# Modulation weights used as plain float32 stationary tiles, the opening re-ordered, and four modulation groups moved to the second chunk stage

### What is the reference?

```python
    s_lat = jax.nn.silu(c)[:, None, :]
    s_ctx = jax.nn.silu(c_ctx)[None, None, :]
...
        mod_l = jnp.split(s_lat @ w_mod[i] + b_mod[i], 6, axis=-1)
        mod_c = jnp.split(s_ctx @ w_mod[i] + b_mod[i], 6, axis=-1)
        h_lat = modulate(rms_norm(x_lat, norm1_g[i]), mod_l[0], mod_l[1])
        h_ctx = modulate(rms_norm(x_ctx, norm1_g[i]), mod_c[0], mod_c[1])
            y_ctx, y_lat = gdn_mixer(h_ctx, h_lat, not last, gdn_w_in[j], gdn_conv_w[j], gdn_a_log[j],
                                     gdn_dt_bias[j], gdn_norm_g[j], gdn_w_out[j])
...
        x_lat = x_lat + mod_l[2] * y_lat
        h_lat = modulate(rms_norm(x_lat, norm2_g[i]), mod_l[3], mod_l[4])
        x_lat = x_lat + mod_l[5] * conv_glu(h_lat, ffn_w_in[i], ffn_conv_w[i], ffn_conv_b[i], ffn_w_out[i])
```

### What does the change do?

The modulation weights are no longer split. Each 128x128 piece of a raw block is the stationary operand of one plain float32 matmul, and the unsplit vectors (svec, two columns) move; the result falls directly into columns, so the copy, the turn and their buffers go. Blocks of modulation weights are marked plain, and the feeds of ScalarE and VectorE skip them. The opening loads a small first part of the constants and x ahead of all weights, adds the squares on VectorE rather than in pairs on GpSimd, and leaves the context's normalisation to chunk stage 0. Groups 4 to 7 come in chunk stage 0 (after projections 0, 2, 4 and 6), groups 8 to 11 in chunk stage 1 (after projections 0 to 3). The 8-slot ring of raw blocks is kept for the first 32 blocks rather than 48. The decay computation moves later by one projection.

```diff
-EARLY = 48
+EARLY = 32
+MOD_CHUNKS = ({0: 4, 2: 5, 4: 6, 6: 7}, {c: 8 + c for c in range(4)})
+FIRST = 130
...
     def act_feed(self, *group, ahead=1):
...
+            if b in self.plain:
+                continue
...
+    def take_plain(self, key, n):
+
+        if self.off + n > BL or self.blk not in self.plain:
+            self.next_block()
+            self.plain.add(self.blk)
+            self.pe.wait_ge(self.arrived(self.blk))
+        w = self.raw[self.slot(self.blk)][:, self.off:self.off + n]
+        self.plan.append((self.blk, self.off, key, n))
+        self.off += n
+        return w
...
-        pe.wait_ge(self.act.at("shi"), self.dve.at("slo"))
+        pe.wait_ge(self.dve.at("svec"))
         for k in ks:
-            hi, lo = self.take(self.mod_key(g, k), 512)
-            pe.mm(b[0:4, :], self.shl[:, k, :], hi, k == 0, False)
-            pe.mm(b[0:4, :], self.shl[:, k, :], lo, False, k == 7)
+            w = self.take_plain(self.mod_key(g, k), 512)
+            for c in range(4):
+                pe.mm(b[:, 2 * c:2 * c + 2], w[:, c * 128:c * 128 + 128], self.svec[:, k, :], k == 0 and c == 0, k == 7, skip=True)
...
     def pe_start(self):
         K, pe = self, self.pe
-        lat, ctx = ("lat",), ("ctx",)
+        lat = ("lat",)
         K.pe_mod(2)
+        pe.wait_ge(K.loaded("first"))
+        K.pe_sums(lat, [K.HSQ[:, 0, :]], 4, lambda k: K.dve.at("sqs", 7))
         K.pe_mod(3, range(4))
-        K.pe_mod_turn(2, K.mrow)
+        K.pe_spread(lat, 4)
         K.pe_mod(3, range(4, 8))
-        pe.wait_ge(K.loaded("consts"))
-        K.pe_sums(lat, [K.HSQ[:, k, :] for k in range(0, 8, 2)], 4, lambda k: K.pool.at("sq2", *lat, k))
-        K.pe_mod(0, range(4))
-        K.pe_mod_turn(3, K.mrow)
-        K.pe_spread(lat, 4)
-        K.pe_mod(0, range(4, 8))
-        K.pe_sums(ctx, [K.CSQ[:, k, :] for k in range(0, 8, 2)], 2, lambda k: K.pool.at("sq2", *ctx, k))
-        K.pe_mod(1, range(4))
-        K.pe_mod_turn(0, K.mrow)
-        K.pe_spread(ctx, 2)
-        K.pe_mod(1, range(4, 8))
-        K.pe_mod_turn(1, K.mrow)
+        K.pe_mod(0)
+        K.pe_mod(1)
         pe.mark("end", "norm1")
...
     def mod_step(self, hg, c):
 
-        return (4 + c if hg == 0 and c < 8 else None), (3 + c if hg == 0 and 1 <= c < 9 else None)
+        return MOD_CHUNKS[hg].get(c), MOD_CHUNKS[hg].get(c - 1)
...
                 new, old = K.mod_step(hg, c)
-                if old is not None:
-                    K.pe_mod_turn(old, K.mrow2)
                 if new is not None:
                     K.pe_mod(new)
                 c += 1
+                if (hg, kind, i) == (0, "q", 1):
+                    K.pe_sums(("ctx",), [K.CSQ[:, k, :] for k in range(0, 8, 2)], 2, lambda k: K.pool.at("sq2", "ctx", k))
...
         K.load("vecs", K.VEC, d["vecs"])
-        for b in range(NRAW):
+        K.load("first", K.CON[:, 0:FIRST], d["consts"][:, 0:FIRST])
+        K.load("x", K.x, d["xT"])
+        for b in range(NWIDE):
             K.sp_issue(b)
-        K.load("x", K.x, d["xT"])
-        for b in range(NRAW, NWIDE):
-            K.sp_issue(b)
-        K.load("consts", K.CON, d["consts"])
-        K.load("ctx", K.CT, d["ctxT"])
```

More of the change, by code:

```diff
@@ L42, in const_table @@
     add("ones", np.ones((128, 1)))
+    add("mhalf", np.full((128, 1), -0.5))
     pair = (r // 64) == (c // 64)
@@ L64, in const_table @@
     add("half2", np.stack([i < 64, i >= 64], 1))
-    add("both2", np.stack([(i < 4) & (i % 2 == v) for v in range(2)], 1))
-    add("mhalf", np.full((128, 1), -0.5))
     return cols, np.concatenate(parts, 1)
@@ L388, in __init__ @@
         self.s_load = {n: S(f"s_load_{n}") for n in
-                       ("vecs", "consts", "ctx", "x", "levels", "x2_0", "x2_1", "x2_2", "x2_3", "buckets", "lines", "bias", "mem0",
+                       ("vecs", "first", "consts", "ctx", "x", "levels", "x2_0", "x2_1", "x2_2", "x2_3", "buckets", "lines", "bias", "mem0",
                         "mem1", "out")}
@@ L396, in __init__ @@
         self.wd = self.line = None
-        self.block_of, self.nblk = {}, 0
+        self.block_of, self.nblk, self.plain, self.split, self.place_of = {}, 0, set(), [], {}
         self.layout()
@@ L463, in layout @@
         self.svec = self.sb("svec", m + 144, [128, 8, 2])
-        self.shl = self.sb("shl", m + 160, [128, 8, 4], F32R)
         self.lb = self.sb("lb", m + 192, [128, 2, 2, 2, 8])
@@ L500, in layout @@
         self.barow = self.sb("barow", U + 6456, [32, 768])
-        self.mrow = self.ring("mrow", [self.sb("mrow", W + 12288 + 512 * i, [4, 512]) for i in range(2)])
-        self.mrow2 = self.ring("mrow2", [self.sb("mrow", U + 5432 + 512 * i, [4, 512]) for i in range(2)],
-                               lambda: K.ended("norm1"))
         self.OT = self.sb("ot", X, [128, 4, 2, 512])
@@ L664, in arrived, with feed_until, hi_free @@
         return (self.s_weights[s], 16 * (n + 1))
+    def feed_until(self, group, ahead):
+        b = self.block_of.get(group, 0)
+        for _ in range(ahead):
+            b += 1
+            while b in self.plain:
+                b += 1
+        return min(b, self.nblk - 1)
+    def hi_free(self, b):
+        i = self.place_of[b]
+        return self.pe.at("used", self.split[i - NHI]) if i >= NHI else None
     def act_feed(self, *group, ahead=1):
-        act, pe = self.act, self.pe
-        last = min(self.block_of.get(group, 0) + ahead, self.nblk - 1)
+        act = self.act
+        last = self.feed_until(group, ahead)
@@ L670, in act_feed @@
         while act.fed <= last:
             b = act.fed
[L672 to L675, removed]
             act.fed += 1
+            if b in self.plain:
+                continue
+            act.wait_ge(self.arrived(b), self.hi_free(b))
+            act.cp(self.whi[:, self.place_of[b] % NHI, :], self.raw[self.slot(b)]).then_inc(act("whi", b), 1)
@@ L678, in dve_feed @@
     def dve_feed(self, *group, ahead=1):
         act, dve = self.act, self.dve
-        last = min(self.block_of.get(group, 0) + ahead, self.nblk - 1)
+        last = self.feed_until(group, ahead)
         while dve.fed <= last:
             b = dve.fed
+            dve.fed += 1
+            if b in self.plain:
+                continue
             dve.wait_ge(self.arrived(b), act.at("whi", b))
-            hi = self.whi[:, b % NHI, :].bitcast(F32)
+            hi = self.whi[:, self.place_of[b] % NHI, :].bitcast(F32)
@@ L685, in dve_feed, with next_block @@
             dve.tt(self.wlo[self.slot(b)], self.raw[self.slot(b)], hi, ALU.subtract).then_inc(dve("wlo", b), 1)
-            dve.fed += 1
-    def take(self, key, n):
[L690 to L697, removed]
+    def next_block(self):
+        if self.blk >= 0:
+            self.pe.mark("used", self.blk)
+        self.blk += 1
+        self.off, self.skip = self.skip, 0
@@ L698, in take @@
+    def take(self, key, n):
+        if self.off + n > BL or self.blk in self.plain:
+            self.next_block()
+            self.place_of[self.blk] = len(self.split)
+            self.split.append(self.blk)
+            self.pe.wait_ge(self.act.at("whi", self.blk), self.dve.at("wlo", self.blk))
+        hi = self.whi[:, self.place_of[self.blk] % NHI, self.off:self.off + n]
         lo = self.wlo[self.slot(self.blk)][:, self.off:self.off + n]
@@ L886, in pe_mod @@
             self.block_of["mod", g] = self.blk
[L888 to L904, removed]
+            self.skip = 512 if g == 11 else 0
     def dve_mod(self, g):
         dve = self.dve
-        dve.wait_ge(self.pe.at("modt", g))
-        v = self.ps["modt", g][:, 0:8].rearrange("p (c v) -> p c v", v=2)
+        dve.wait_ge(self.pe.at("mod", g))
+        v = self.ps["mod", g][:, 0:8].rearrange("p (c v) -> p c v", v=2)
         dve.tt(self.modv[:, 4 * g:4 * g + 4, :], v, bcl(self.vec("b_mod")[:, 4 * g:4 * g + 4], 2), ALU.add).then_inc(dve("modv", g), 1)
-        dve.also("ps", "modt", g)
+        dve.also("ps", "mod", g)
     def pe_start(self):
         K, pe = self, self.pe
-        lat, ctx = ("lat",), ("ctx",)
+        lat = ("lat",)
         K.pe_mod(2)
+        pe.wait_ge(K.loaded("first"))
+        K.pe_sums(lat, [K.HSQ[:, 0, :]], 4, lambda k: K.dve.at("sqs", 7))
         K.pe_mod(3, range(4))
-        K.pe_mod_turn(2, K.mrow)
+        K.pe_spread(lat, 4)
         K.pe_mod(3, range(4, 8))
-        pe.wait_ge(K.loaded("consts"))
-        K.pe_sums(lat, [K.HSQ[:, k, :] for k in range(0, 8, 2)], 4, lambda k: K.pool.at("sq2", *lat, k))
-        K.pe_mod(0, range(4))
-        K.pe_mod_turn(3, K.mrow)
-        K.pe_spread(lat, 4)
-        K.pe_mod(0, range(4, 8))
-        K.pe_sums(ctx, [K.CSQ[:, k, :] for k in range(0, 8, 2)], 2, lambda k: K.pool.at("sq2", *ctx, k))
-        K.pe_mod(1, range(4))
-        K.pe_mod_turn(0, K.mrow)
-        K.pe_spread(ctx, 2)
-        K.pe_mod(1, range(4, 8))
-        K.pe_mod_turn(1, K.mrow)
+        K.pe_mod(0)
+        K.pe_mod(1)
         pe.mark("end", "norm1")
@@ L941, in act_start @@
```

(94 more changed lines are left out.)

### Where does the old version spend its time?

How to read it: one execution, slowest core, us unless ns; L and a number is a source line. 1 busy time by engine, 2 the same in 40 slices (tenths; PEclk the granted TensorE clock), 3 DMA queues, 4 the chain that set the end, 5 groups by cost and what they waited for, 6 DMA issues and landing times.

```text
span 3798.2 us, 59716 instructions
## 1 busy us (share of the span) xinstructions
PE 3626.4 (95%) x25058; PEld 2920.6 (77%) x25058; DVE 1927.2 (51%) x2901; ACT 1525.7 (40%) x2602; POOL 862.4 (23%) x847
## 2 busy tenths in 40 slices
PE   6999899999999999989999999999999899999999
PEld 3679779878887667768887888875778688878887
DVE  5666566655355656653344443446565523454343
ACT  5534333333233456643234322234664522343222
POOL 1123323312020324431101111113354211002020
PEclk7999999999999999999999999999999999999999
DMA  6310120133232111112333223220211132322232
GB/s 245 124 45 3 36 55 4 41 102 99 95 100 83 45 56 57 62 39 84 100 100 100 95 94 100 94 72 23 78 62 62 40 98 97 118 82 94 95 99 89
DMA packets 81970, 300.79 MB, mean 79 GB/s; under 512 B 8872, under 2 KB 10024, under 8 KB 81064
## 3 DMA queue, kind: packets, MB, share of 16 engines
q1 hardware_dynamic: 80672, 294.90, 23.4%
q10 hardware_dynamic: 1032, 2.10, 0.5%
HBM read 292.76 MB, written 4.19 MB: 78 GB/s over the span
## 4 chain that ended last, share of the span: by engine, by line
PE 72%; DVE 11%; ACT 6%; issue 5%; POOL 4%; DMA 1%; SPq 0%; DVEq 0%; POOLq 0%; ACTq 0%
PE ps L208 71%; DVE ac L247 2%; DVE wlo L239 2%; DVE he L247 1%; ACT whi L227 1%; PE ps L213 1%; DVE hc L2532 1%; ACT ha L227 1%; POOL p L243 1%; ACT L227 1%; DVE ha L239 1%; DVE ws L247 1%; ACT sg L227 1%; ACT wp L228 1%; DVE sml L2000 1%
## 5 line engine op out<-in xcount | busy, mean ns | idle before, releaser
L239 DVE TENSOR_TENSOR wlo<-wraw,whi 128x1024 fp32r<-128x1024 f32 x537 | 691.5, 1293 | 732.5 <-ACT whi L227 731.7
L208 PE MATMUL ps<-hh,whi 128*128 128x512 f32 x1856 | 737.5, 397 | 7.6 <-ACT p L228 1.9
L208 PE MATMUL ps<-hh,wlo 128*128 128x512 f32 x1856 | 728.7, 393 | 0.0
L208 PE MATMUL ps<-hl,whi 128*128 128x512 f32 x1856 | 728.4, 392 | 0.0
L227 ACT ACTIVATE whi<-wraw 128x1024 fp32r<-128x1024 f32 x537 | 559.6, 1050 | 209.5 <-PE ps L208 169.7
L208 PEld LDWEIGHTS ps<-hh,whi 128*128 128x128 f32 x1856 | 352.1, 190 | 92.1 <-ACT hh L227 6.5
L208 PEld LDWEIGHTS ps<-hh,wlo 128*128 128x128 f32 x1856 | 351.8, 190 | 74.6
L208 PEld LDWEIGHTS ps<-hl,whi 128*128 128x128 f32 x1856 | 352.0, 190 | 71.6
L208 PE MATMUL ps<-u,u 64*64 64x64 f32 (+1 forms) x6016 | 222.1, 225 | 16.5 <-DVE u L239 9.7
L208 PEld LDWEIGHTS ps<-u,u 64*64 64x64 f32 x6016 | 202.7, 134 | 34.7 <-DVE u L239 13.4
L208 PE MATMUL ps<-gh,wlo 128*128 128x512 f32 x528 | 205.4, 389 | 0.0
(11 more groups left out here) (416 smaller groups left out, 6873.4 us busy)
## 6 DMA issues: line engine op xcount, KB each, us to landing
wraw<-weights SPq DMA_DIRECT2D x537, 512.0 KB, 3.3
x<-xT SPq DMA_DIRECT2D x1, 2048.0 KB, 11.9
bias_lines<-ln ACTq DMA_DIRECT2D x1, 2048.0 KB
x<-xT SPq DMA_DIRECT2D x4, 512.0 KB, 5.3
xmf<-memT SPq DMA_DIRECT2D x2, 1024.0 KB, 5.4
out<-x SPq DMA_DIRECT2D x4, 512.0 KB, 2.6
bias<-bias_lines SPq DMA_DIRECT2D x1, 1536.0 KB, 8.0
con<-consts SPq DMA_DIRECT2D x1, 1379.0 KB, 16.6
```

What stands on the lines that cost most here:

```text
L208: self.last, self.open = self.e.matmul(out, lhsT, rhs, start=start, stop=stop, skip_group_check=skip), True
L239: return self.e.tensor_tensor(out, a, b, op)
```

### What were the times without the change?

| | us |
|---|---|
| time, median of 3 executions | 3801.59 (3801.27 to 3805.49) |
| span of the profiled execution | 3798.2 |
| PE busy in the span | 3626.4 (95%) |
| DVE busy | 1927.2 (51%) |
| ACT busy | 1525.7 (40%) |
| POOL busy | 862.4 (23%) |
| PE's share of the chain that ended last | 72% |

### What happened to the run time?

Run time went up by 1.7%.

The changed kernel takes 3868.19 us (median of 4 executions, 3863.28 to 3874.66), the kernel before 3803.54 us (median of 4). The ratio is 1.0173, with a 95% interval of 1.0159 to 1.0187: slower, by 64.7 us. The profiled spans are 3798.2 and 3866.1 us, 67.9 us apart.

The account below looks back on a forecast made before the run. The prediction took TensorE to set the pace in the opening and both chunk stages, with gaps waiting for weight halves. Its terms, +9, +10, +2.5, -3 and +40, were summed as +46, giving 3848 us, range 3789 to 3866.

Parts of the forecast that it names:

- The clock falls inside each group: Modulation groups: narrow matmuls drop the granted clock; some 10 us a group and 2 us for what follows, 12 in all.
- The opening ends near 71 us: Opening: first matmul near 10 us, 256 narrow instructions at low clock 57 us, sums and spread 4 us: +9.
- First chunk stage, 9.5 us longer: First chunk stage: four groups of 12 us replace eight of 4.7, +10; context's sums +2.5; fewer splits -3.
- the relief: First chunk stage: 32 fewer VectorE splits return most of 11.3 us of waits, and some slow stretches: -3.
- Second chunk stage, 40 us longer: Second chunk stage: four groups of 12 us, 48, of which 8 fall into existing gaps: +40.
- The addition: Whole kernel: the terms for the opening and both chunk stages were said to make +46 together, so 3848 us.
- The strongest way to the other side: Clock stays high: opening ends near 46 (-16), first stage gains 16, second loses 23: 3793 us; chance 0.25 for faster.

### Why was the prediction right in direction and wrong in size?

**The main cause.** The change is slower because modulation groups made of two-column matmuls lose TensorE's high clock. Before, a group was 16 matmuls of 512 moving columns and a turn, 4.7 us; after, it is 64 narrow instructions, which would take 6.5 to 7.7 us at the high clock but take some 10 to 14 us as run. With the same raw float32 pieces moving as 504 columns over two-column weights, and the weight traffic unchanged, the granted clock stayed at 1.00 through the groups looked at, a group took 7.8 us, and the time fell by 56.7 us in one step (3854.8 to 3798.1 us, both with the collision below removed; 59.9 us when each is held against the kernel before of its own series), of a loss of 64.7. The second cause is a collision of the groups in the second chunk stage with a 2 MB store: with the store issued behind the groups the kernel took 13.4 us less (3854.8 us). Together they are 70 us, somewhat more than the whole loss; the run with wide matmuls also leaves out the turn of the rows, about 1 us a group, and its vectors hold only the first eighth of their sum. At 3798.1 us, against 3803.3 for the kernel before in the same series, it also shows that with the clock held the change is about even and no gain. Moving the four groups back to the first chunk stage gave nothing more: 3856.7 us, against 3854.8 with the later store alone.

**The forecast was** 3848 us, between 3789 and 3866; measured were 3868.2. The direction and the mechanism of the clock held, the size did not. The step that failed is the term for the second chunk stage: +40 us were put down and 60.6 measured, above all because 17 us of waits for weight blocks behind the store stood at nothing. A slip in adding the terms, of 12.5 us, hid that the forecast belonged higher.

- *The clock falls inside each group.* Right. The granted clock went from 1.00 to 0.50 inside the first group of the first chunk stage, with TensorE busy all the time; the group took 10.6 us, where some 10 were forecast, and the projection behind it began at the slow pace, 0.43 us a matmul instead of 0.23. The forecast read this from the column sums of the kernel before, where 3.9 us of narrow matmuls had brought the clock down.
- *The opening ends near 71 us.* Right: 70.8. The first matmul started at 11.1 us (forecast 10), and 256 narrow instructions went at 0.21 us each, the pace of the low clock.
- *First chunk stage, 9.5 us longer.* Measured 2.8. The price of the groups was about right; the relief was mis-sized. With the 10 us forecast for the groups and 2.5 for the context's sums, the relief must have been about 10 us, where 3 were put down. TensorE's waits for low halves in the stage fell from 11.3 to 3.8 us, with 32 splits fewer on VectorE and ScalarE; that is 7.5 of it, and the rest was not taken apart. With the wide matmuls and the clock held, the stage took 154.1 us, 16.6 less than the 170.7 before.
- *Second chunk stage, 40 us longer.* Measured 60.6. With the store issued later it was 43.7, or 10.9 for each of the four groups; at the 12 us forecast for one, 4 us fell into gaps and not 8. The other 17 are waits for weight blocks behind the store (13.3 and 3.8 us), a term that the sum did not have. The forecast counted TensorE's work alone and never asked how fast a group now consumes blocks: four in 8 to 11 us, out of a ring of four slots, where a projection takes one in 5.5 us or more. With the store out of the way the same ring left no such wait. The kernel before had landings of up to 20 us behind the same store and hid them all.
- *The addition.* The terms written, +9, +10, +2.5, -3 and +40, are 58.5, not the 46 that the text has. Added rightly they give 3860 us. Of the 21.9 us between 46 and the 67.9 of the spans, this slip is 12.5; the terms make the other 9.4: 20.6 too little for the second stage, 0.6 and 6.7 too much for the opening and the first stage, and 3.9 that were gained after the second stage, which no run here explains. So the surplus in the first stage covered a part of the miss in the second, by luck.
- *The strongest way to the other side* named 3793 us for a clock that stays high, with the opening ending near 46 us, the first stage 16 us shorter and the second 23 longer. The run with wide float32 matmuls and the store moved is the nearest to it, by another form of matmul: 50.4 us, 16.6 shorter and 30.7 longer, and 3798.1 us. That the totals are so close is partly luck, as the second stage was 8 us worse than named and the part behind it 5 us shorter than before.

The Trainium skill, "TensorE: Matmul & The Clock Gate", section "What's actually happening", says that the array's clock has a default low state, and that activity releases it, by how busy TensorE has been recently. The two levels agree with this trace, which has stretches of 0.50 and 1.00. A busy PE in the profile was not enough for the high one: in the first group of the first chunk stage PE was busy for 100% of each microsecond and the clock fell all the same, while it stayed at 1.00 through a group of 504 moving columns on two-column weights.

The Trainium skill, "DMA: Bandwidth & Descriptors", section "Rules for kernel authors", says that an outermost dimension below 16, such as a leading broadcast, confines a DMA to at most as many engines. The store's outermost dimension is 8. The trace fits: never more than eight of its packets are under way, and it takes 42.6% of 16 engines' time from 485 to 505 us while the DMA's total is little above 50 GB/s in many slices, and weight blocks land only after up to 21.9 us. That the confinement is the reason was not tried.

### What carries over to other kernels?

Price a matmul form at both clocks, and look in the trace for what the form itself does to the clock; "the same time at full clock" was no equality here, where two forms of some 7.8 us at the high clock ended 57 us apart over twelve groups. In this kernel the vector-by-matrix product was better made with the matrix moving.

When work is moved or made cheaper for the engines that feed it, ask how many blocks in how many microseconds the new place takes and what else is on the DMA queues there; a slow landing that was hidden by a slow consumer comes out when the consumer changes.

### What did the runs show of the hardware that was not expected?

- The clock column says 1.00 for the whole opening of the changed kernel, while 160 narrow instructions in a row took 0.213 us each, the pace that they have at 0.50 in the run with the extra 256-column matmuls (8 in 1.71 us) and not that at 1.00 (8 in 0.95 us). The first record of the clock in this trace starts at 74.9 us, where the matmuls of the first projection quicken from 0.43 to 0.23 us; ahead of it the column has no record to go by. So the column of a stretch at the start of a trace is not to be believed without the pace beside it. The Trainium skill, "TensorE: Matmul & The Clock Gate", section "Seeing it yourself", warns that the trace's records of the clock can be unreliable; here the pace settled it.
- Extra plain float32 matmuls of 256 columns behind every eight narrow instructions did not keep the clock; with them the kernel took 3919.2 us, 51 more than without.
- Where a projection starts in its block was worth 39 us: with all eight late groups in the first chunk stage and starts at the block's beginning the kernel took 3895.4 us, and TensorE waited 27.3 us for low halves from 900 us on; with starts in the block's middle it took 3856.7 us, with 1.9 us of such waits.
